# The first modulations by halves of the features, and the first six weight slabs multiplied in two goes

## The edit

The eight first tiles become 16 parts of 512 KB: part m holds, for one block of 128 rows of `ada_w`, one half of the features of both `sh_a` and `sc_a`. Parts 0 to 7 are the first 512 features, parts 8 to 15 the second 512. As soon as the first half of the modulations is there, the first half of `h` is made, and the halves of slabs 0 to 5 that stand against it (the contraction's first four blocks of 128) are multiplied, each slab into a PSUM bank of its own. The other halves follow when the second half of `h` is there. `turn_probs` and `attend` of the first pair of heads move behind, into and after slab 6, `scores` of the second pair ahead of slab 6. The core of the diff:

```diff
-FIRST_TWO = (SC_A, SH_A)
-ADA = [(0, FIRST_TWO[m // 4], m % 4, (m + 1) % 3, m // 4) for m in range(8)]
-ADA += [(0, G_A + c3, kp, c3, c3) for kp in range(4) for c3 in range(3)]
+FIRST_MODS = 8
+ADA = [None] * FIRST_MODS
+ADA += [(0, G_A + c3, kp, 0 if (c3, kp) == (2, 3) else (4 * c3 + kp) % 3, c3) for c3 in range(3) for kp in range(4)]
...
     if m < ADA_LATER:
-        return 3 + m - FIRST_MODS
+        return 3 if m == FIRST_MODS else 5 if m < FIRST_MODS + 3 else m - 5
...
-                sp.wait_ge(ada_acc, summed(max(ada_last(m) + 1, min(m - 2, FIRST_MODS))))
+                sp.wait_ge(ada_acc, summed(ada_last(m) + 1))
...
+            first_part(0)
+            first_part(1)
             sp.dma_start(xt[:], x[0].rearrange("(t p) d -> p t d", p=P)).then_inc(x_loaded, 16)
             for m in range(2, 6):
-                first_mod(m)
+                first_part(m)
...
+            first_part(6)
+            first_part(7)
+            first_slab(0, 0)
+            first_slab(1, 0)
+            for n in range(2, FIRST):
+                first_part(2 * n + 4)
+                first_part(2 * n + 5)
+                first_slab(n, 0)
+            for n in range(FIRST):
+                first_slab(n, 1)
+                load_later(Slab(n))
...
+            pe.wait_ge(ada_acc, first_summed(1))
+            keep_warm(20)
+            turn_half(0)
+            turn_half(1)
             pe.wait_ge(rows_loaded, 16 * N_VECTORS)
             T.transpose(ps[:, 2, 0:P], rowsB, ident[:]).then_inc(tab_turned, 1)
             keep_warm(10)
...
+            last.then_inc(ada_reduced, 1)
+            keep_warm(12)
...
+                def first_pairs():
+
+                    pe.wait_ge(first_mod_ready, 3)
+                    first_three(0)
+                    first_slab(1, 0)
+                    pe.wait_ge(tab_ready, 2)
+                    first_slab(2, 0)
+                    pe.wait_ge(first_copied, 2)
+                    first_slab(3, 0)
+                    first_slab(4, 0)
+                    pe.wait_ge(ada_acc, summed(FIRST_MODS))
+                    reduce_mods(MODS_FIRST[1], (1,))
+                    first_slab(5, 0)
+                    pe.wait_ge(mod_ready, 2)
+                    first_three(1)
+                    first_slab(1, 1)
+                    first_slab(2, 1)
+                    scores(2)
+                    for n in range(3, FIRST):
+                        first_slab(n, 1)
+                    pe.wait_ge(s_biased, 1)
+                    scores(5)
...
+                def later_mods():
+                    pe.wait_ge(ada_acc, summed(ADA_LATER))
+                    reduce_mods(2, (1, 2), 256, 16)
+
                 row_last_two(n + 2, OP_ACC[l], heads(2), heads(3), lambda: pe.wait_ge(o_ready, PAIRS * l + 4),
-                             (lambda: turn_heads(PAIRS)) if l else None, (0, 0, 0))
+                             (lambda: turn_heads(PAIRS)) if l else later_mods, (0, 0, 0) if l else (0, 1, 1))
```

More of the change, by code:

```diff
@@ L187, in loads @@
     def loads(self):
-        return sum(2 if i in TWO_LOADS else 1 for i in range(self.raw_place, self.first + 1, RAW))
+        return sum(2 if i in TWO_LOADS else 1 for i in range(FIRST + self.raw_place, self.first + 1, RAW))
     @property
@@ L890, in _, with turn_half @@
-            for t, c in BY_HALF:
-                turn_scaled(0, t, c)
+            def turn_half(c):
+                pe.wait_ge(xs_ready, 3 + c)
+                for pair in range(2):
+                    for f in range(2):
+                        for t in range(ST):
+                            k, at = 4 * c + 2 * pair + f, f * S + t * P
+                            last = T.transpose(ps[:, TURN[0][2 * c + pair], at:at + P], yg[:, t, k * P:(k + 1) * P], ident[:])
+                    last.then_inc(turned, 1)
@@ L971, in pair @@
                         return
-                    col_slab(n, z=0 if first else None)
+                    if l == 0 and j == 2:
+                        col_slab(n, meanwhile=lambda: turn_probs(1, TURNED_FIRST), at=5)
+                        attend(1, ATTENDED_FIRST)
+                    else:
+                        col_slab(n)
                     col_slab(n + 1)
@@ L1441, in pair @@
                     values_out(n + 2)
-                    if l and not first:
+                    if l:
                         heads_hi(j, slice(2 * j - 2, 2 * j))
-                for j in range(PAIRS):
+                if l == 0:
+                    first_pairs()
+                for j in range(0 if l else 2, PAIRS):
                     pair(j, Slab(ATTN[l] + 3 * j), j == 0)
```

466 lines of the change are left out of this document (283 added, 183 removed).

## The computation

```python
c_act = jax.nn.silu(c)
for i in range(DEPTH):
    mod = (c_act @ ada_w[i] + ada_b[i])[:, None, :]          # 1024 x 6144 weights
    sh_a, sc_a, g_a, sh_f, sc_f, g_f = jnp.split(mod, 6, axis=-1)
    h = rms_norm(x, norm_g[i, 0]) * (1.0 + sc_a) + sh_a
    y = moba_attention(h, moba_w_qkv[i // 2], moba_w_o[i // 2], rel_bias)   # layer 0: plain causal attention at 256 tokens
    x = x + g_a * rms_norm(y, norm_g[i, 1])
    h = rms_norm(x, norm_g[i, 2]) * (1.0 + sc_f) + sh_f
    x = x + g_f * rms_norm(swiglu(h, ffn_w_in[i], ffn_w_out[i]), norm_g[i, 3])
```

## The kernel as it stood

| | us |
|---|---|
| median of 3 runs | 940.7 (940.27 to 941.69) |
| the profiled execution's own time | 943.21 |
| its span | 941.4 |
| PE busy in the span | 910.7 (97%) |
| start of the first matmul of slab 0 | 39.27 |

### One profiled run, no edit

One profiled execution on the slowest core, in us unless ns is written; L12 is line 12 of the kernel. 1 busy time (PEld: TensorE's weight loads), 2 busy tenths in 40 slices (PEclk: granted clock), 3 DMA queues, 4 the chain that ended last, 5 costly groups with the idle time before them and its releaser, 6 DMA issues.

```text
span 941.4 us, 14253 instructions
## 1 busy us (share of the span) xinstructions
PE 910.7 (97%) x5755; PEld 817.4 (87%) x5757; DVE 684.1 (73%) x917; ACT 512.2 (54%) x811; POOL 16.7 (2%) x64
## 2 busy tenths in 40 slices
PE   4999999999999999999999999999999999999996
PEld 2899987999999988999798888898987999999975
DVE  5789976887868877998877665566797855555566
ACT  2555547543444466877674444445793744444464
POOL 2000000000000000000010000000000000000000
PEclk9899999999999999999999999999999999999998
DMA  8899861999887854764579655564345765566511
GB/s 337 306 376 378 334 188 55 363 385 326 290 303 254 319 178 155 249 227 157 198 271 329 191 192 179 185 210 131 106 147 196 242 206 181 190 193 222 199 45 45
DMA packets 128803, 212.74 MB, mean 226 GB/s; under 512 B 7793, under 2 KB 96994, under 8 KB 128738
## 3 DMA queue, kind: packets, MB, share of 16 engines
q1 hardware_dynamic: 127234, 206.58, 64.2%
q0 software_dynamic: 1504, 5.26, 1.6%
HBM read 210.75 MB, written 1.06 MB: 225 GB/s over the span
## 4 chain that ended last, share of the span: by engine, by line
PE 87%; ACT 5%; DVE 5%; issue 1%; DMA 1%; SPq 0%; DVEq 0%; ACTq 0%
PE ps L681 25%; PE ps L682 25%; PE ps L683 25%; PE ps L732 2%; PE ps L734 2%; PE ps L740 1%; PE ps L958 1%; DMA ada_raw<-in_ada_w 1%; DVE w_lo L1709 1%; DVE w_lo L1702 1%; ACT w_hi L1228 1%; ACT yg L1275 1%; ACT w_hi L1224 1%; PE ps L825 1%; PE ps L874 1%
## 5 line engine op out<-in xcount | busy, mean ns | idle before, releaser
L1702 DVE TENSOR_TENSOR w_lo<-raw,w_hi 128x1024 fp32r<-128x1024 f32 x145 | 177.4, 1223 | 118.8 <-ACT w_hi L1224 118.7
L1224 ACT ACTIVATE w_hi<-raw 128x1024 fp32r<-128x1024 f32 x145 | 153.0, 1055 | 200.5 <-PE ps L683 176.8
L681 PE MATMUL ps<-h_hi,w_hi 128*128 128x256 f32 x912 | 259.2, 284 | 0.0
L683 PE MATMUL ps<-h_hi,w_lo 128*128 128x256 f32 x912 | 258.1, 283 | 0.0
L682 PE MATMUL ps<-h_lo,w_hi 128*128 128x256 f32 x912 | 258.0, 283 | 0.0
L1709 DVE TENSOR_TENSOR w_lo<-raw,w_hi 128x1024 fp32r<-128x1024 f32 x145 | 176.8, 1219 | 2.3 <-ACT w_hi L1228 2.2
L681 PEld LDWEIGHTS ps<-h_hi,w_hi 128*128 128x128 f32 x912 | 174.9, 192 | 1.0
L682 PEld LDWEIGHTS ps<-h_lo,w_hi 128*128 128x128 f32 x912 | 174.9, 192 | 1.0
L683 PEld LDWEIGHTS ps<-h_hi,w_lo 128*128 128x128 f32 x912 | 174.9, 192 | 0.0
L1228 ACT ACTIVATE w_hi<-raw 128x1024 fp32r<-128x1024 f32 x145 | 151.9, 1047 | 6.1 <-DMA raw<-in_ffn_w_in 1.7
L681 PE MATMUL ps<-w_hi,o_hi 128*128 128x512 f32 x264 | 104.7, 397 | 1.2 <-DVE w_lo L1709 1.1
(11 more groups left out here) (319 smaller groups left out, 1231.8 us busy)
## 6 DMA issues: line engine op xcount, KB each, us to landing
ada_raw<-in_ada_w SPq DMA_DIRECT2D x31, 1024.0 KB, 8.8
raw<-in_ffn_w_in SPq DMA_DIRECT2D x52, 512.0 KB, 5.8
raw<-in_ffn_w_out SPq DMA_DIRECT2D x44, 512.0 KB, 6.6
raw<-in_ffn_w_in SPq DMA_DIRECT2D x72, 256.0 KB, 3.9
raw<-in_w_up SPq DMA_DIRECT2D x32, 512.0 KB, 4.6
raw<-in_w_down SPq DMA_DIRECT2D x32, 512.0 KB, 4.6
raw<-in_moba_w_qkv SPq DMA_DIRECT2D x24, 512.0 KB, 9.3
raw<-in_diff_w_qkv SPq DMA_DIRECT2D x20, 512.0 KB, 4.8
```

What stands on the lines that cost most here:

```text
L681: T.matmul(out_ap, hi_s, hi_m, start=start, stop=False, skip_group_check=True)
L683: return T.matmul(out_ap, lo_s, hi_m, start=False, stop=stop, skip_group_check=True)
L1224: A.activation(w_hi[:, n.place, FRONT], raw[:, n.raw_place, FRONT], ACT.Copy).then_inc(front_hi, 1)
L1702: V.tensor_tensor(w_lo[:, n.place, FRONT], raw[:, n.raw_place, FRONT], w_hi[:, n.place, FRONT].bitcast(F32), ALU.subtract).then_inc(front_ ...
```

## Measured

The edit cost 1.4% of the run time.

| | before | after |
|---|---|---|
| median, us | 940.55 (940.27 to 941.69, 4 runs) | 955.72 (954.39 to 956.11, 4 runs) |
| ratio | | 1.0135, 95% interval 1.0099 to 1.0171 |
| profiled execution, its span | 943.21, 941.4 | 955.46, 953.7 |
| first matmul of slab 0 | 39.27 | 31.50 |
| slab 6 | 79.70 | 70.99 |

By the medians the kernel is slower by 15.2 us. The ratio on record, 1.0135, is not the quotient of these two medians (that is 1.0161); by it the kernel is slower by 12.7 us, with an interval of 9.3 to 16.1. The two traces differ by 12.3 us of span, and all of it lies ahead of the feed-forward. The other 2.9 us of the medians' difference are in neither trace: the profiled execution of before was 2.7 us above its median, that of after at its own.

What follows compares the result with a forecast made beforehand. PE, busy 97% of the span, was taken as the bound, with DMA and DVE full from 60 to 100 us. Terms 6.1 + 1.7 + 2.3 = +10.1 on the 940.7 median gave 950.8 us, range 937.5 to 956.

Steps and rivals of the forecast that it cites:

- The first half of h: At the start: earlier parts, transposes, zeros and reductions bring slab 0's first matmul to 32.2 us, 7.1 us earlier.
- The transposes and the clock: At the start: transposes do not count as clock activity, so zeros behind them start cold; otherwise first matmul at 30.5.
- The first six slabs: Slabs 0 to 5 in halves, with waits, one reduction and two scores: 40.7 us, so slab 6 starts at 72.9.
- What the late attend holds up: From slab 6: heads, slab 8, chunks 11 and 14, slab 10, keys; third pair's scores at 98.2, 6.1 us late.
- the estimate of 6.8: Loads of chunk 14 and slab 10: a skill formula gives 6.8 us, which would make the total 1.9 lower.
- ACT is a single file: Third pair: ACT has slab 10 ahead of slab 7's keys, nobody overtakes, and PE waits 11.0 us.
- The clock behind that wait: Behind PE's wait at the third pair: idle lowers the clock, 1.7 us lost (0 if held, 3 if lost twice).
- The reduction inside the output projection: Output projection: PE waits 2.4 us for chunk 19 before the reduction; term +2.3 us.
- rival D: Output projection: clock falls there too after idle and a light reduction, matmuls lose 1.7 more; 952.5, within slower's 0.74.
- At nothing: Priced at zero: shorter part rows, loads of slabs 0 to 5, ACT's copies of x's second half, biases.
- two slabs ahead of need: From slab 11 on: chunk loads come two slabs before they are needed while PE is no faster; no cost.

Runs made afterwards that it cites:

- k7: Changed kernel with DVE adding chunks 8 to 11 earlier, ahead of slab 5's second half and later steps; 952.5 us, 1.0090 of before.
- k3: Changed kernel with DVE adding chunk 11 ahead of the low part of the first heads and of slab 8; 954.7 us, 1.0109 of before.
- k10: Changed kernel with the first pair's probabilities turned and applied right behind the second pair's scores, ahead of slab 6; 953.7 us, 1.0121 of before.
- k2: Changed kernel with ACT copying the third pair's queries, keys and turned probabilities ahead of the high parts of slabs 9 and 10; 952.0 us, 1.0088 of before.
- k1: Changed kernel with matmuls of zeros in PE's three waits (20, 20 and 11); 950.0 us, 1.0065 of before.
- k4: Changed kernel with DVE adding chunk 18 ahead of slab 15 and chunk 19 ahead of slab 16; 949.9 us, 1.0065 of before.
- k6: k4 with the output projection's reduction 32 columns wide, as in before, instead of 16; 949.2 us, 1.0052 of before.
- k9: k8 with DVE taking the fourth pair's heads and biases ahead of chunk 16, and ACT copying turned probabilities ahead of slab 15; 943.3 us, 1.0007 of before.
- k5: k2 with the same keys-first order of ACT's copies in the fourth pair too; 953.2 us, 1.0102 of before.
- k8: Changed kernel with the edits of k5, k6 and k7 together; 942.7 us, 0.9988 of before.
- k12: k9 with late loads, copies and reductions reordered, plus ten matmuls of zeros ahead of the first normalised tokens' transposes; 939.3 us, 0.9971 of before.

## Afterwards

### Why the prediction was right, and where a step was not

- *The first half of h.* Forecast 32.2, measured 31.50. The two agree in part by luck. The 16 transposes took 1.97 us, not the cold 3.67: zeros stood 1.8 us ahead of them. The ten zeros behind them took 2.32, not 3.8. The later zeros ran cold in this execution (4.90 for 11; in the others 2.54 for 11 or 2.75 for 12), which gave part of it back.
- *The transposes and the clock.* The prediction took over a rule that it cites, that transposes do not count as activity, so that the zeros behind them start cold. The later traces do not bear this out. In k7 PE was idle for 4.50 us, then did nothing but the 16 transposes; the granted clock went from 0.50 to 1.00 at 22.3, before they had ended, and all ten zeros ran warm (first two rows PE in order of time, then windows):

```profile
19.34 3.40 PE L934 MATMUL ps<-ident,yg 128*128 128x128 f32 x16 [4.50 <-DVE yg L1972]
22.68 2.32 PE L878 MATMUL ps<-zeros 128*128 128x512 bf16 x10
...
21.00:22.00 1.00, 1.00 (x7) 1.00 (x6) 1.00 (x1) 0.00 (x0) 0.00 (x0) 0.50 1.07 379
23.00:24.00 1.00, 1.00 (x7) 0.41 (x5) 0.18 (x1) 1.00 (x3) 0.00 (x0) 1.00 1.07 373
```

- *The first six slabs.* Forecast 40.7 us, measured 39.5 (31.50 to 70.99): slab 6 at 71.0 instead of 72.9. The waits at slabs 3 and 4 are not in this trace, presumably since the cold zeros gave DVE a start; in the other runs they are 0.6 and 0.5, where the forecast had 0.6 and 0.9.
- *What the late attend holds up.* The numbers held: from slab 6 on, slab 8's high part was done at 11.0 (forecast 11.0), its low part at 12.4 (12.4), chunk 11 at 14.9 (15.0), slab 10 was there at 23.3 (23.7), and the scores came at 24.9 (25.3). The two loads took 8.3 us from chunk 14's issue, forecast 8.7; the estimate of 6.8 set beside it was too short. The shift was +3.8, forecast +6.1, mostly by the earlier slab 6. Of the wait, 5.25 us stood ahead of the transposes and not "a little": the queries' copy is behind slab 9 in ACT's order, and slab 9 was late as well. **And the reason was only half right.** The chain of waits is there, yet taking chunk 11 or the attend out of it won 0.4 and 0.2 us (k3, k10). The other half is the stream ahead of slab 10: the forecast took chunks 9 to 13 as given and followed the queue from the attend on alone. DVE, which adds 16 parts ahead of slab 5's second half, comes to chunk 8 only at 59.85; so the loads have gaps at 60 to 80 us, and from 84 on the DMA engines are full (share 1.04 from 84 to 98). Two paths of nearly the same length ended there, and I had priced one. k7, which shortens both, won 3.6. That the sum of this term came out so well is luck in so far as it names only one of them.
- *ACT is a single file.* This step was right, and it was the lever: with the keys ahead of the slabs the whole wait at the third pair goes (k2), though most of what it wins is lost again at the next wait as long as that one stays.
- *The clock behind that wait.* Forecast 1.7, measured 2.35 (k1, and 4.99 against 2.64 us).
- *The reduction inside the output projection.* This term was mis-sized: forecast +2.3, measured 6.0 (25.48 less 19.47). The wait was 2.46, forecast 2.4. What the sum left out was rival D's mechanism, which I had not held the likeliest and had priced at 1.7: the reduction itself ran 1.45 us longer, and nine matmuls behind it 2.0. Part of this comes without any wait (1.6 us in k4 against k6), behind the light reduction alone; that is a term that the sum lacks. Whether the narrower reduction, which I had seen in the diff and not priced, is its cause is open (k9).
- *At nothing.* Slab 15 came late (ACT waited 6.5 us for it), and from slab 8 to the last attend it took 0.35 us more than before; "two slabs ahead of need" was wrong there. No other wait stands in the trace.

In sum: forecast +10.1; in the traces +12.5 at the feed-forward's first matmul and +12.3 in the span. That is 2.3 less at the chain, 0.65 more clock behind it, 3.7 more in the output projection and 0.35 for slab 15. Added to before's median, 940.7, the traces' 12.3 would give 953.0. The median of after, 955.7, lies higher and only 0.3 us inside the upper end of the range, 956; the ratio on record gives 12.7 us, near the traces. Where the medians' other 2.9 us come from stays open.

### What to carry to other kernels

Before you follow one late instruction through the queues, compare the DMA share in the windows ahead of it: if the loads have gaps there, the last link of the chain is not all that holds the data, and taking it out alone can win next to nothing (0.4 us in k3). An engine that copies results and prepares weights in one order should take the results first, since whatever stands behind a transfer in that order waits for it; but expect the wait to move on to the next such place (k2, k5, k8, k9), and judge by the distance over all of them. And behind slab 0 each wait of 2.3 us or more on TensorE was followed by the low clock as well, a cost of its own. Matmuls of zeros in the wait gave that part back in two places (2.35 us in k1, 1.7 in k12); ahead of the light reduction they gave back only half (1.6 of 3.3), since the clock fell behind it all the same.
